# Gate products in F32R parts inside the units of the hidden stage, one-hots built token by token, high parts in three buffers

**Profile.** The page is one execution under the profiler, slowest core; times in us unless marked ns, Lnnn a source line. Parts: engine busy times, 40 slices in busy tenths (PEclk is TensorE's granted clock), DMA queues, the critical chain, the costliest instruction groups (busy, mean ns, idle before and its releaser), DMA issues.

```text
span 2453.4 us, 33207 instructions
## 1 busy us (share of the span) xinstructions
PE 2307.6 (94%) x12935; PEld 1958.8 (80%) x12935; DVE 1534.7 (63%) x2567; ACT 893.1 (36%) x1175; POOL 1130.3 (46%) x554
## 2 busy tenths in 40 slices
PE   6999999959888999999999999999999999999998
PEld 4998899747648987787778878888788888888886
DVE  4766579455722167887899887775555555555552
ACT  3434455561222133323345444455332232222221
POOL 0333246154623246556655765455554444444441
PEclk8999999988998999999999999999999999999999
DMA  7221122647654345555547886686665554455440
GB/s 269 69 87 54 57 72 69 187 139 221 192 189 121 83 121 143 129 154 130 136 131 183 246 249 191 170 216 184 237 229 205 191 202 178 182 204 205 188 154 35
DMA packets 307405, 392.67 MB, mean 160 GB/s; under 512 B 14545, under 2 KB 257637, under 8 KB 302914
## 3 DMA queue, kind: packets, MB, share of 16 engines
q1 hardware_dynamic: 212162, 302.86, 40.5%
q10 hardware_dynamic: 91664, 75.54, 9.5%
q0 software_dynamic: 3456, 12.58, 1.6%
HBM read 305.70 MB, written 81.26 MB: 158 GB/s over the span
## 4 chain that ended last, share of the span: by engine, by line
PE 56%; DVE 4%; POOL 3%; DMA 2%; ACT 1%; issue 1%; ACTq 0%; DVEq 0%
PE bank L2589 28%; PE bank L2046 22%; PE bank L2540 3%; DVE work L2266 2%; POOL utL_hid L2036 2%; DMA work<-sample_rows_dram 1%; DVE work L2269 1%; PE bank L2545 1%; DVE ut_hid L2025 1%; PE bank L2527 1%; POOL work L2224 0%; DVE work L2339 0%; ACT utH_hid L2032 0%; DMA work<-in_peer_u_dram,eu_sm 0%; POOL work L1967 0%
## 5 line engine op out<-in xcount | busy, mean ns | idle before, releaser
L2036 POOL TENSOR_TENSOR utL_hid<-ut_hid,utH_hid 128x1024 fp32r<-128x1024 f32 x128 | 348.0, 2719 | 329.5 <-ACT utH_hid L2032 328.9
L2046 PE MATMUL bank<-pH,utH_hid 128*128 128x512 f32 x1024 | 407.0, 397 | 13.4 <-POOL utL_hid L2036 13.4
L2046 PE MATMUL bank<-pH,utL_hid 128*128 128x512 f32 x1024 | 399.7, 390 | 0.0
L2046 PE MATMUL bank<-pL,utH_hid 128*128 128x512 f32 x1024 | 399.6, 390 | 0.0
L2589 PE MATMUL bank<-area,work 128*128 128x512 f32 x1536 | 350.8, 389 | 0.0
L2589 PEld LDWEIGHTS bank<-area,work 128*128 128x128 f32 x1536 | 288.3, 188 | 59.9
L2025 DVE STREAM_TRANSPOSE ut_hid<-u_hid 128x1024 f32<-128x1024 f32 x128 | 158.8, 1241 | 146.8 <-POOL utL_hid L2036 127.1
L2202 POOL TENSOR_TENSOR pL<-work,pH 128x1024 fp32r<-128x1024 f32 x64 | 155.1, 2423 | 193.8 <-ACT pH L2445 193.7
L824 POOL TENSOR_TENSOR wL_in<-wb_in,wH_in 128x1024 fp32r<-128x1024 f32 x52 | 129.4, 2488 | 243.7 <-ACT wH_in L777 243.7
L864 PE MATMUL ps_in<-hH_in,wH_in 128*128 128x260 f32 x816 | 238.2, 292 | 2.4 <-DVE projarea L915 1.4
L2046 PEld LDWEIGHTS bank<-pH,utH_hid 128*128 128x128 f32 x1024 | 193.0, 188 | 56.5 <-POOL utL_hid L2036 18.7
(11 more groups left out here) (533 smaller groups left out, 4457.8 us busy)
## 6 DMA issues: line engine op xcount, KB each, us to landing
u_hid<-in_peer_u_dram SPq DMA_DIRECT2D x256, 256.0 KB, 5.0
work<-in_peer_v_dram SPq DMA_DIRECT2D x64, 1024.0 KB, 4.9
hidden_dram<-ge_hid ACTq DMA_DIRECT2D x64, 512.0 KB, 3.1
gates_dram<-area ACTq DMA_DIRECT2D x16, 2048.0 KB, 10.3
wb_in<-in_w_in_dram SPq DMA_DIRECT2D x26, 1024.0 KB, 5.3
wstage<-in_w_ada_dram SPq DMA_DIRECT2D x32, 512.0 KB, 4.9
area<-hidden_dram SPq DMA_DIRECT2D x16, 1024.0 KB, 6.8
area<-gates_dram SPq DMA_DIRECT2D x16, 1024.0 KB, 8.7
```

The source lines that it names most:

```text
L2036: self.nc.gpsimd.tensor_tensor(self.utL[:, u % 2], self.ut[:, u % 2], self.utH[:, u % 2].bitcast(F32), ALU.subtract).then_inc(self.low, 1)
L2046: mm = self.nc.tensor.matmul(self.pa[u % 2][:, :], w[:, u % 2, k, :], x[:, k, :], start=(n == 0), stop=(n == 3 * KD - 1))
```

**Old kernel.**

| what | value |
|---|---|
| median of three runs | 2455.06 us (2452.28 to 2457.01) |
| profiled execution, its own time | 2455.18 us |
| its span, first to last instruction | 2453.4 us |
| mean granted TensorE clock, share of full | 0.973 |
| PE busy | 2307.6 us (94%) |
| DVE busy | 1534.7 us (63%) |
| POOL busy | 1130.3 us (46%) |
| ACT busy | 893.1 us (36%) |

**Reference program.**

```python
best, pos = lax.top_k(cand, PEER_TOPK)
idx = jnp.take_along_axis(cand_idx, pos, axis=-1)
gates = jax.nn.softmax(best, axis=-1)
u = peer_u[idx]
act = jax.nn.gelu(jnp.einsum('thkd,td->thk', u, xb).astype(jnp.float32), approximate=False)
wts = (gates * act).astype(xb.dtype)
return jnp.einsum('thk,thkd->td', wts, peer_v[idx])
```

**Change tried.** Each gate product is now made of two F32R products: the gate is split into a high and a low F32R part, and the column one-hot is multiplied by the row one-hot scaled with each, both summed in PSUM. VectorE builds the three F32R one-hots of each token by itself, with one `tensor_scalar` each (12 of 128 columns per quad); GpSimd no longer takes part, and there are two buffers of one-hots instead of three. A unit's gate products are issued between its big matmuls, after the k-th group of three for k = 1, 4 and 7. The high parts have three buffers; `turn` and `move_high` run one unit further ahead than before, and the wait for a free buffer of the low part moves into `move_low`.

```diff
-        self.utH = sb("utH", [P, 2, KD, P], F32R)
+        self.utH = sb("utH", [P, 3, KD, P], F32R)
...
     def move_high(self, act, u):
         act.wait_ge(self.turned, u + 1)
-        if u >= 2:
-            act.wait_ge(self.hidden, u - 1)
-        self.nc.scalar.activation(self.utH[:, u % 2], self.ut[:, u % 2], ACT.Copy).then_inc(self.high, 1)
+        if u >= 3:
+            act.wait_ge(self.hidden, u - 2)
+        self.nc.scalar.activation(self.utH[:, u % 3], self.ut[:, u % 2], ACT.Copy).then_inc(self.high, 1)
 
     def move_low(self, pool, u):
         pool.wait_ge(self.high, u + 1)
-        self.nc.gpsimd.tensor_tensor(self.utL[:, u % 2], self.ut[:, u % 2], self.utH[:, u % 2].bitcast(F32), ALU.subtract).then_inc(self.low, 1)
-
-    def hide(self, pe, u):
+        if u >= 2:
+            pool.wait_ge(self.hidden, u - 1)
+        self.nc.gpsimd.tensor_tensor(self.utL[:, u % 2], self.ut[:, u % 2], self.utH[:, u % 3].bitcast(F32), ALU.subtract).then_inc(self.low, 1)
+
+    def hide(self, pe, u, between):
...
+            if k in between:
+                between[k]()
         mm.then_inc(self.hidden, 1)
...
-    OH = 3
+    OH = 2
...
-                for q in QUADS[u]:
-                    if q % 2:
-                        pool.wait_ge(m["compared"], q + 1)
-                        nc.gpsimd.tensor_tensor(oh[q % OH][:, 0], oh[q % OH][:, 0], bcast(S.sel[:, 2, 4 * q:4 * q + 4], 2, P), ALU.mult).then_inc(m["hot_pool"], 1)
...
-                V.tensor_tensor(o, iota4, bcast(S.sel[:, 0:2, 4 * q:4 * q + 4], 3, P), ALU.is_equal).then_inc(m["compared"], 1)
-                if q % 2 == 0:
-                    dve.wait_ge(m["compared"], q + 1)
-                    V.tensor_tensor(o[:, 0], o[:, 0], bcast(S.sel[:, 2, 4 * q:4 * q + 4], 2, P), ALU.mult).then_inc(m["hot_dve"], 1)
+                    dve.wait_ge(m["lowered"], q // (L // 4) + 1)
+                for t in range(4):
+                    of = lambda n: S.sel[:, n, 4 * q + t:4 * q + t + 1]
+                    V.tensor_scalar(o[:, 0, t, :], S.iota[:, :], of(0), high_gates[:, 4 * q + t:4 * q + t + 1].bitcast(F32), ALU.is_equal, ALU.mult)
+                    V.tensor_scalar(o[:, 1, t, :], S.iota[:, :], of(0), low_gates[:, 4 * q + t:4 * q + t + 1], ALU.is_equal, ALU.mult)
+                    last = V.tensor_scalar(o[:, 2, t, :], S.iota[:, :], of(1), None, ALU.is_equal)
+                last.then_inc(m["hot"], 1)
...
             H.turn(dve, 0)
             H.turn(dve, 1)
             dve.wait_ge(kept, 17)
+            H.turn(dve, 2)
             for u in range(UNITS):
-                if u + 2 < UNITS:
-                    H.turn(dve, u + 2)
+                if u + 3 < UNITS:
+                    H.turn(dve, u + 3)
...
                 for q in QUADS[u]:
                     one_hots(q)
...
-                if u + 1 < UNITS:
-                    H.move_high(act, u + 1)
+                if u + 2 < UNITS:
+                    H.move_high(act, u + 2)
...
-                if q % 2:
-                    pe.wait_ge(m["hot_pool"], q // 2 + 1)
-                else:
-                    pe.wait_ge(m["hot_dve"], q // 2 + 1)
+                pe.wait_ge(m["hot"], q + 1)
...
+                o = oh[q % OH]
                 for t in range(4):
-                    mm = nc.tensor.matmul(quad[q % 4][:, t, :], oh[q % OH][:, 1, t, :], oh[q % OH][:, 0, t, :], start=True, stop=True)
+                    nc.tensor.matmul(quad[q % 4][:, t, :], o[:, 2, t, :], o[:, 0, t, :], start=True, stop=False)
+                    mm = nc.tensor.matmul(quad[q % 4][:, t, :], o[:, 2, t, :], o[:, 1, t, :], start=False, stop=True)
...
-                H.hide(pe, u)
+                H.hide(pe, u, {k: (lambda q=q: place(q)) for k, q in zip((1, 4, 7) if u < TAIL else (1, 3, 5), QUADS[u])})
...
-                for q in QUADS[u]:
-                    place(q)
```

More of the change, by code:

```diff
@@ L2044, in hide @@
         for k in range(KD):
-            for w, x in ((self.utH, self.S.pH), (self.utH, self.S.pL), (self.utL, self.S.pH)):
-                mm = self.nc.tensor.matmul(self.pa[u % 2][:, :], w[:, u % 2, k, :], x[:, k, :], start=(n == 0), stop=(n == 3 * KD - 1))
+            for w, x in ((self.utH[:, u % 3], self.S.pH), (self.utH[:, u % 3], self.S.pL), (self.utL[:, u % 2], self.S.pH)):
+                mm = self.nc.tensor.matmul(self.pa[u % 2][:, :], w[:, k, :], x[:, k, :], start=(n == 0), stop=(n == 3 * KD - 1))
                 n += 1
+            if k in between:
+                between[k]()
         mm.then_inc(self.hidden, 1)
@@ L2097, in expert_phase @@
         res, rs, rt = carve(work, at, (P, 3, P)), carve(work, at + 384, (PH * B, 3, TOPK)), carve(work, at + 432, (B, 3, P))
-        assert at + 432 + 384 <= 12288 and 12288 + 1024 * OH <= WORK
-        oh = [carve(work, 12288 + 1024 * i, (P, 2, 4, P)) for i in range(OH)]
+        low_gates = carve(work, at + 816, (P, T))
+        assert at + 816 + T <= 12288 and 12288 + 1536 * OH <= WORK
+        oh = [carve(work, 12288 + 1536 * i, (P, 3, 4, P), F32R) for i in range(OH)]
+        high_gates = carve(S.sel_area, 2 * N, (P, N), F32R)
         keys, keysT = carve(work, 8320, (P, 2, P)), carve(work, 8576, (P, 2, P))
@@ L2121, in expert_phase @@
         gb = [carve(sc, 2048, (P, NTB, JG, TB)), flat(H.u[1]).rearrange("p (a b c) -> p a b c", b=JG, c=TB)]
-        wH = [carve(sc, 4096, (P, JG, T), F32R), H.utH[:, :, :, :].rearrange("p a k n -> p (a k n)").rearrange("p (a b) -> p a b", b=T)]
+        wH = [carve(sc, 4096, (P, JG, T), F32R), H.utH[:, 0:2, :, :].rearrange("p a k n -> p (a k n)").rearrange("p (a b) -> p a b", b=T)]
         wL = [carve(sc, 6144, (P, JG, T), F32R), H.utL[:, :, :, :].rearrange("p a k n -> p (a k n)").rearrange("p (a b) -> p a b", b=T)]
@@ L2126, in expert_phase @@
         m = {n: sem(n + "_ex") for n in ("own", "shifted", "gates", "picked", "hit", "res", "res_t", "res_s", "s_shifted", "s_gates", "s_res", "s_moved",
-                                         "compared", "hot_dve", "hot_pool", "multiplied", "staged", "stored0", "stored1",
+                                         "lowered", "hot", "multiplied", "staged", "stored0", "stored1",
                                          "numbered", "us_in0", "us_in1", "xs_in0", "xs_in1", "dotted", "gelued_s", "weighed_s", "vs_in", "mixed_s", "accs")}
@@ L2238, in _ @@
                         gather_v(b)
+                if u == TAIL:
+                    pool.wait_ge(m["hot"], T // 4)
                 if TAIL <= u < TAIL + JG:
@@ L2256, in _ @@
             own = Chain(dve, m["own"])
-            iota4 = bcast(bcast(S.iota[:, :], 1, 4), 1, 2)
             dve.sem_inc(w_low, 2 * JG)
@@ L2264, in one_hots @@
                 if q % (L // 4) == 0:
-                    dve.wait_ge(m["res_s"], q // (L // 4) + 1)
-                V.tensor_tensor(o, iota4, bcast(S.sel[:, 0:2, 4 * q:4 * q + 4], 3, P), ALU.is_equal).then_inc(m["compared"], 1)
-                if q % 2 == 0:
-                    dve.wait_ge(m["compared"], q + 1)
-                    V.tensor_tensor(o[:, 0], o[:, 0], bcast(S.sel[:, 2, 4 * q:4 * q + 4], 2, P), ALU.mult).then_inc(m["hot_dve"], 1)
+                    dve.wait_ge(m["lowered"], q // (L // 4) + 1)
[5 more added lines that the diff above has]
+                last.then_inc(m["hot"], 1)
             def select(i, r):
@@ L2387, in _ @@
                     select(i, r)
+                if 1 <= i <= NC and r == 5:
+                    toks = slice((i - 1) * L, i * L)
+                    dve.wait_ge(m["res_s"], i)
+                    V.tensor_tensor(low_gates[:, toks], quad[5][:, 2, :], high_gates[:, toks].bitcast(F32), ALU.subtract).then_inc(m["lowered"], 1)
                 for q in QUADS[u]:
@@ L2426, in _ @@
                 nc.scalar.activation(S.sc[:, n // 4, 4 * (n % 4):4 * (n % 4) + 4, :], quad[n % 4], ACT.Copy).then_inc(kept, 1)
-                if n == 11:
-                    H.move_high(act, 0)
+                if n in (11, 13):
+                    H.move_high(act, (n - 11) // 2)
             def evict(q):
@@ L2467, in _ @@
                     act.wait_ge(m["res_t"], i)
-                    nc.scalar.activation(S.sel[:, :, (i - 1) * L:i * L], quad[5][:, 0:3, :], ACT.Copy).then_inc(m["res_s"], 1)
+                    nc.scalar.activation(S.sel[:, 0:2, (i - 1) * L:i * L], quad[5][:, 0:2, :], ACT.Copy)
+                    nc.scalar.activation(high_gates[:, (i - 1) * L:i * L], quad[5][:, 2, :], ACT.Copy).then_inc(m["res_s"], 1)
                 if u == 71:
@@ L2554, in _ @@
                         pe.wait_ge(m["res_s"], i - 1)
+                        pe.wait_ge(m["lowered"], i - 1)
                     for q in range(3):
@@ L2562, in _ @@
                     pe.wait_ge(m["res_s"], NC)
+                    pe.wait_ge(m["lowered"], NC)
                     for q in range(3):
@@ L2707, in program @@
         with ExitStack() as experts:
-            S.sel = sb(experts, "sel", [P, 3, N])
+            S.sel_area = Area(nc, experts, "sel", 3 * N)
```

(1 more changed line is left out.)

**After the run.** The edit cost 17.8% of the run time.

The kernel after takes 2893.58 us (median of four runs, 2890.45 to 2894.49) against 2456.03 us before (median of four, 2452.28 to 2461.66): 1.1777 times as long, 95% interval 1.1752 to 1.1802. It is slower, as forecast, but by 437 us instead of 222 us, and above the stated range of 2605 to 2770 us.

What follows compares the result with a forecast made beforehand. The prediction took TensorE as the bound before, and a ring of waits after: 11.7 us a unit, sixty units 702 us instead of 479.5, 222 us more, so 2678 us, between 2605 and 2770; chance of slower 0.95.

Steps and rivals of the forecast that it cites:

- an order of waits: VectorE's list for a unit: transpose for u + 3 first, then the one-hots TensorE wants after six matmuls; 222 us more.
- the ring: Unit with two quads: low part, transpose, two quads of one-hots, second product, nine big matmuls, hand-overs; 11.7 us a unit.
- the sum of the ring: Low part 2.41, transpose 1.24, two quads at 2.4, second product 0.98, big matmuls 2.07, hand-overs 0.2: 11.7 us.
- hand-overs: Passing of work between engines within one unit's round of waits, estimated at 0.2 us.
- The middle term: VectorE's second quad of 12 small instructions, placed between the first quad and the second product; 2.4 us.
- The small VectorE instructions: Twelve one-hot instructions a quad on VectorE, taken at 0.2 us each back to back, 2.4 us a quad.
- The way out that the prediction named: VectorE gets ahead, products hide between big matmuls, TensorE's 17 us idle go: about 2438 us; chance of faster 0.03.
- little to win: Units with gate products: TensorE busy 462 of 479.5 us, so waits hold little that could be won.
- The guess that two F32R passes cost about what two f32 passes do: Gate product on TensorE: the second product of a unit takes about 0.98 us.

**Why the prediction had the sign right and the size wrong.**

**The main cause, as predicted, is an order of waits.** VectorE's list for a unit began with a transpose that waits for the low part (GpSimd's) of the next unit, this for the end of TensorE's unit before, and TensorE asked for the one-hots behind that transpose in its own unit. The trace after shows TensorE waiting in all 60 units with gate products, 302 us in all, and VectorE 450 us at the transpose; the stretch went from 479.5 to 917 us, which is the whole difference. Moving the one-hots ahead of the transpose, with every instruction kept, took the kernel from 2893.6 to 2563.1 us: 330 us of the loss are the order, the fall of the clock behind its waits included. Leaving out the second product and its one-hot on top of that took it to 2451.9 us, 0.9992 times the kernel before: 111 us more are VectorE's work, which bounds as soon as the ring is open. That run also leaves out 57 us of TensorE's matmuls (an estimate, 512 of 0.11 us), so the two shares are not an exact split of the 437 us.

**The step that failed is the sum of the ring.** It gave 11.7 us for a unit with two quads; one read from the trace takes 14.94 us, and the mean of the 60 units is 15.3 us.

| part of the ring | predicted us | measured us |
|---|---|---|
| low part, transpose | 3.65 | 3.65 |
| one-hots of the first quad | 2.4 | 2.86 |
| from there to the second product | 2.4 | 5.14 |
| second product, nine big matmuls, hand-overs | 3.25 | 3.29 |

- *The middle term was taken from the wrong engine.* The sum put VectorE's second quad there. TensorE is working meanwhile, on the first product and the nine big matmuls ahead of the second, and that is longer: 5.14 against 2.86 us. Even at full clock it was 2.99 us, in a kernel whose wait was filled with 18 extra big matmuls a unit.
- *The clock was taken as given.* The sum had no term for it. Granted 1.00 ahead of the wait, it was 0.50 (1.2 of 2.4 GHz) after TensorE had stood idle for 5.3 us; big matmuls started 0.43 us apart, not 0.24 us. With the 18 extra matmuls in the wait a unit took 13.25 us and the kernel 2781.8 us (one run), 112 us less than without them. In the unit of the table the clock's share is 5.14 - 2.99 = 2.15 us; times 60, an estimate, 129 us. The Trainium skill, in TensorE: Matmul & The Clock Gate, section "What's actually happening", says that the throttled level is the default and that activity lifts it. The trace agrees: 0.50 behind the wait, 0.99 over the same units in the kernel before.
- *The small VectorE instructions were sized a little low.* They start 0.24 us apart, not 0.2 us; a quad is 2.86 us, not 2.4 us, which is 0.46 us of the 3.24 us that the ring was too short.

**The way out that the prediction named was no way out.** It had VectorE getting ahead of the ring and the kernel at about 2438 us. With the one-hots ahead of the transpose VectorE did get out of the ring, and the kernel took 2563 us: in a stretch of 450 us VectorE was busy for 449.3 us, and TensorE still waited 89.7 us for one-hots over all units. Its work for a unit, which the prediction never added up, is 2.13 quads of 2.86 us, the transpose of 1.25 us, and about 2.1 us in which it stands still beside GpSimd's low part: 9.4 us, against TensorE's 5.54 us and 2.13 products of 0.9 us, 7.5 us.

**What held.** Before the change TensorE bounded, busy for 462 of the 479.5 us. That there was little to win is not shown: with the ring open and the second product left out the kernel came back to the time before, not below it, but there TensorE was busy for only 434.8 of 480 us and still waited 52.4 us for one-hots. The guess that two F32R passes cost about what two f32 passes do held at full clock: eight short matmuls 0.11 us apart, 0.89 us a quad, where the f32 passes took 0.98 us.

**What to carry to other kernels.**

When work is moved between two engines' lists, follow each new wait round until it comes back to its own engine; if the way back ends in the same unit and not in one before, every duration on it adds up. For each stretch of that ring take the longer of the two engines' parts, and take TensorE's part at the clock it will have after standing idle, not at the clock of the trace before. Then add up each engine's own list for a unit, as the ring's opening only uncovers the next bound; here it was VectorE.

**What the runs showed of the hardware.**

- One small VectorE instruction (`tensor_scalar`, one SBUF input of 128 columns) lasted 2.41 us instead of 0.34 us when it started 0.15 us after a GpSimd `tensor_tensor` of 2.48 us, and ended with it. In that kernel, with the one-hots ahead of the transpose, giving the GpSimd work to VectorE, the busiest engine, at 1.22 us a unit, shortened the stretch with gate products from 590 to 542 us. The Trainium skill, in SBUF — State Buffer, section "Who interferes with whom", says that VectorE in a two-port mode and GpSimd contend, and that the one that issues second is blocked for the whole instruction of the other. The trace agrees with the block, 2.41 us beside 2.48 us; in which mode the VectorE instruction ran no run here shows.
- A `tensor_scalar` of 128 columns with two per-partition scalars had a median of 338 ns and held back the next by 0.26 us; with one such scalar it was 278 ns and 0.20 us.
- Short F32R matmuls of 128 columns, each with its own weights, started 0.11 us apart at a granted clock of 1.00 and 0.21 us apart at 0.50; big ones of 512 columns 0.23 and 0.43 us.
